# Opening a fused decoder layer block by block: one modulation piece per feature block

## The chip, the core and the metric

The kernel runs on one core of a Trainium2 chip. The metric is the device time of one execution in microseconds (us), taken as the median of several runs. TensorE (PE in the profile) multiplies matrices, VectorE (DVE), ScalarE (ACT) and GpSimd (POOL) work on tiles, and SyncE (SP) issues the transfers between HBM and the on-chip memory. The engines meet through semaphores only.

## The reference

One layer of a decoder trunk, for 2048 prompt tokens and 8 x 8 sample tokens, width 1024. A conditioning vector c gives six modulation vectors. Cut to what matters here:

```python
mod = silu(c) @ w_ada + b_ada                       # (6 * 1024) per sequence
sh1, sc1, g1, sh2, sc2, g2 = split(mod, 6)
h = x * (1 + sc1) + sh1
proj = h @ w_in                # conv parts b, c, x (256 each), gMLP u, v (512 each), pool (256)
y_a = b * conv3(c * x)                              # short gated convolution
y_b = u * (tril(w_s) @ layer_norm(v) + b_s)         # per head, chunks of 128 positions
y_c = (trailing_means(pool) - pool) @ pool_w * pool_scale
x = layer_norm(alpha * x + g1 * (concat(y_a, y_b, y_c) @ w_out))
h2 = x * (1 + sc2) + sh2
x = layer_norm(alpha * x + g2 * (relu(h2 @ w_up) ** 2 @ w_down))
```

Everything is float32. The kernel gets its precision from splitting: each operand is a high part and a low part, and a product is three matmuls (hi*hi, hi*lo, lo*hi).

## The kernel before

**Tiling.** The prompt goes through in four groups of 512 tokens (four token tiles of 128); the 64 sample tokens ride with the last group. The width of 1024 is eight feature blocks of 128, called k = 0 to 7 below. The mixer of a group reads 24 weight slabs of 512 KB: four for v (slab n holds blocks 2n and 2n+1 of w_in's v columns), twelve for the other projections F0 to F11, eight for the output. The MLP follows for all groups.

**A weight slab** is loaded by SP into one of three buffers `w_raw` (line 635). ACT copies its high part (`hi_part`, line 998), POOL subtracts for the low part (`lo_part`, line 898, two instructions), and PE may then use it (`lo_done`).

**The opening.** Before v of group 0 can be multiplied, x must be modulated. The first eight of the 24 modulation pieces (256 columns of w_ada each, 1 MB) give sc1 and sh1. Piece u = 2n holds 256 columns of sc1 (blocks 2n and 2n+1), piece u = 2n+1 the same columns of sh1. Per piece:

- `ada_product` on PE (line 1248): silu(c) times the piece, in partial sums;
- `ada_sums` on ACT (line 1002) copies them out of PSUM;
- `ada_turn` on PE (line 1265) turns them so that features lie on partitions;
- `ada_turned` on ACT (line 1014, two instructions) adds the bias and writes `modT`.

Then `x0_affine(k)` on ACT (line 1023) scales and shifts block k of x, and `x0_feature(k)` on DVE (lines 1642 and 1643) splits it into high and low part, `hA` (`x_split` counts them). x comes in four chunks of 512 KB, two blocks each. PE does v in slabs, `v_slab(0, n)`: 24 matmuls of 128x512 for two blocks and four tiles, and between two slabs the products and turns of two pieces.

**Around the opening.** DVE's queue waits for the loads of both sample states (`zstate`, `pstate`; lines 716 and 717) at line 1917, ahead of the split of block 0; the states themselves are read in the last group only. After block 7 DVE modulates and splits the sample tokens (`x0_sample`: six instructions on lines 1646, 1647, 1642, 1643), takes the statistics of v (line 1622 and on, one inverse square root), and copies the result of F0 out of PSUM (line 1756). PE runs F0, two more pieces, and then the stage "B" (line 1315, a bias product that reuses F0's bank), which waits for that copy. POOL, after the low parts of two slabs, builds small tables from `prep` (lines 907 to 914). These need `corners()` on SP: four loads of pool_w and, once w_s has landed in `prep`, eight small transfers within the on-chip memory (line 609).

Every queue is in program order. SP's order is written by hand.

Of the kernel before, what the change touches and what calls it, by code (L numbers as in the profile page):

```python
# [157 lines left out]

def ada_col(u):

    if u < ADA_FIRST:
        return (SH1 if u % 2 else SC1) * D + ADA_COLS * (u // 2)
    n = (u - ADA_FIRST) // 2
    return ((G1, G2) if is_gate(u) else (SH2, SC2))[n // 4] * D + ADA_COLS * (n % 4)


def is_gate(u):

    return u >= ADA_FIRST and u % 2 == 0
# [38 lines left out]
def tokens(t):  # L208
    return slice(P * t, P * t + rows_of(t))
# [82 lines left out]
def decoder_layer_kernel(nc, x_prompt, x_sample, x_turned, xs_turned, c_turned, conv_turned, pool_turned,  # L292
# [5 lines left out]
    with ctx:  # L298
# [5 lines left out]
        def sem(name):  # L304
            return ctx.enter_context(nc.semaphore(name))
# [118 lines left out]
        s_tab = sem("s_tab")  # L424
        gate_in = sem("gate_in")
        xs_in = sem("xs_in")
        x0_in = [sem(f"x0_in{j}") for j in range(4)]
        ada_in = [sem(f"ada_in{i}") for i in range(8)]
        ada_mm = sem("ada_mm")
        ada_row = sem("ada_row")  # L430
# [141 lines left out]
        def _(sp):  # L572
            def ada_weights(u):
                if u >= 6:
                    sp.wait_ge(ada_mm, 4 * (u - 5 if u < ADA_FIRST else u - 1))
                sp.dma_start(ada_buffer(u), w_ada[u].rearrange("p (k n) -> p k n", k=KD)
                             ).then_inc(ada_in[u % 8], 16)
# [18 lines left out]
                ada_rows_out(u - 3)  # L596
                ada_rows_load(u)

            def x0_load(j):
                sp.dma_start(x0_chunk[j], x_turned[0, j]).then_inc(x0_in[j], 16)  # L600
# [12 lines left out]

            def slab(g, free=True):
                slot = g % RAW
                if free:
                    sp.wait_ge(lo_done, g - RAW + 1)
                if g < MLP0:
                    n = g % MIX_SLABS
                    dst, src = raw[:, slot, :], w_in[n] if n < SLAB_O else w_out[n - SLAB_O]  # L620
                else:
                    kind, b, i = MLP_ORDER[g - MLP0]
                    k, B = b % BLOCKS, FACTOR_B[i] if kind == "K" else None
                    dst = raw[:, slot, :]
                    if kind == "U":
                        src = w_up[4 * k + i]
                    elif kind == "P":
                        src = w_down_v[:, 4 * k + i, :]
                    elif B >= T1:
                        src = w_mix[B - T1, k]  # L630
                    else:
                        dst = dst.rearrange("p (q n) -> p q n", q=2)
                        col = HALF if B == B22 else 0
                        src = w_pair_v[:, k, :, 0 if B == B11 else 1, col:col + HALF]
                sp.dma_start(dst, src).then_inc(raw_loaded[slot], 16)
                if g < MLP0:
                    weight_mix(g)
# [72 lines left out]
            ada_weights(0)  # L710
            sp.dma_start(tabs[:, :], tables).then_inc(s_tab, 16)
            x0_load(0)
            ada_weights(1)
            slab(0, free=False)
            sp.dma_start(prep[:, 1, :], w_s).then_inc(s_ws, 16)
            sp.dma_start(zstate[:, :, :].rearrange("p c n -> p (c n)"), conv_turned).then_inc(s_pre, 16)
            sp.dma_start(pstate[:, :, :].rearrange("p c n -> p (c n)"), pool_turned).then_inc(s_pre, 16)
            x0_load(1)
            ada_weights(2)
            ada_weights(3)  # L720
            slab(1, free=False)
            x0_load(2)
            ada_weights(4)
            ada_weights(5)
            corners()
            slab(2, free=False)
            x0_load(3)
            ada_weights(6)
            ada_weights(7)
            slab(3)  # L730
            sp.dma_start(xt[:, 4, 0:KD * ST], xs_turned).then_inc(xs_in, 16)
            for half in range(2):
                sp.dma_start(gate_tab[64 * half:64 * half + 64, :, :],
                             bcast(b_s[0].rearrange("(q two) i -> two q i", two=2)[half], 64)
                             ).then_inc(gate_in, 16)
            slab(4)
            ada_piece(8)
            slab(5)
# [130 lines left out]
        def _(pool):  # L869
# [32 lines left out]
            lo_part(0)  # L902
            lo_part(1)

            pool.wait_ge(s_corner, 16 * (4 + NB))
            v = prep[0:ST, 0, 2 * P:2 * P + HEADS * ST].rearrange("p (h i) -> p h i", h=HEADS)
            step(pool.affine_select(out=wsS[0:ST, :, :], in_=v, compare_op=ALU.is_ge, fill=0.0,
# [48 lines left out]
            for g in range(2, N_SLABS):  # L956
# [29 lines left out]
        def _(act):  # L986
# [17 lines left out]
            def ada_turned(u):  # L1004
                act.wait_ge(ada_tr, u + 1)
                bank = 1 + 2 * (u % 2)
                if is_gate(u):
                    act.activation(ada_rows(u), ps[0:1 + NB, bank, 0:ADA_COLS], ACT.Copy).then_inc(ada_T, 1)
                    return
                if u == 0:  # L1010
                    act.wait_ge(s_biasT, 1)
                k = ada_col(u) // P
                for q in range(2):
                    ins = act.activation(modT[:, k + q, :], ps[:, bank, (1 + NB) * q:(1 + NB) * (q + 1)],
                                         ACT.Identity, bias=biasT[:, k + q:k + q + 1])
                ins.then_inc(ada_T, 1)

            def x0_affine(k):
                act.wait_ge(x0_in[k // 2], 16)
                act.wait_ge(ada_T, 2 * (k // 2) + 2)  # L1020
# [124 lines left out]
            ada_sums(0)  # L1145
            hi_part(0, free=False)
            ada_sums(1)
            for n in range(4):
                ada_turned(2 * n)
                ada_turned(2 * n + 1)  # L1150
                x0_affine(2 * n)
                x0_affine(2 * n + 1)
                if n < 3:
                    ada_sums(2 * n + 2)
                    ada_sums(2 * n + 3)
                    hi_part(n + 1, free=False)

            for s in range(SUPERS):
                nt, g0 = tiles_of(s), MIX_SLABS * s
# [75 lines left out]
        def _(pe):  # L1235
# [36 lines left out]
            def v_slab(s, n):  # L1272
# [14 lines left out]
                        ins.then_inc(v_done, 1)  # L1287
                ins.then_inc(slab_used, 1)

            ada_product(1)  # L1290
            ada_turn(0)
            ada_turn(1)
            for n in range(3):
                ada_product(2 * n + 2)
                ada_product(2 * n + 3)
                ada_turn(2 * n + 2)
                ada_turn(2 * n + 3)
                v_slab(0, n)
            v_slab(0, 3)

            def fm_product(g, x, bank, nt):
                pe.wait_ge(lo_done, g + 1)
# [924 lines left out]
```

## Time and profile before

| | us |
|---|---|
| median of 3 runs | 2046.99 (2046.0 to 2047.29) |
| the profiled execution | 2046.98 |
| its span in the trace | 2045.2 |
| TensorE busy | 2010.2 (98%) |
| VectorE / ScalarE / GpSimd busy | 1433.6 / 895.0 / 1457.0 |

The profiled execution takes 1.8 us more than its span in the trace, which starts with the first instruction. A busy share is an average over the span. What the opening costs is read from the waits and the timeline of its first 64 us.

### The profile page before, as it was taken

The page shows a single profiled execution, that of the slowest core. Times are in us where ns is not written, and L with a number is a line of the kernel's source. Part 1 is how long each engine was busy: PE and PEld are TensorE (multiplying, and loading weights), DVE is VectorE, ACT ScalarE, POOL GpSimd, SP SyncE. Part 2 cuts the span into 40 slices and gives each one's busy share as a digit, 9 for nine tenths or more (in the row PEclk, how much of TensorE's full clock was granted, in tenths as well). Part 3 has the DMA queues.
Part 4 walks back from the last instruction along what each step waited for, and adds up shares of the span by engine and source line. Part 5 has one row for each costly group of instructions (what it writes and reads, how often), then busy time and mean ns, then how long its engine had stood idle before and what let it go on. Part 6 is the DMA issues. An engine that isn't in the chain of part 4 may idle for free.

```text
span 2045.2 us, 27557 instructions
## 1 busy us (share of the span) xinstructions
PE 2010.2 (98%) x10278; PEld 1688.0 (83%) x10278; DVE 1433.6 (70%) x1866; ACT 895.0 (44%) x1242; POOL 1457.0 (71%) x1117
## 2 busy tenths in 40 slices
PE   7999999999999999999999999999999999999996
PEld 5678888888987888888888888888888899999995
DVE  3556697795857355587888576888757778775786
ACT  3223222222133654456555554665454655444442
POOL 4355898863433677788888788788788876666686
PEclk9999999999999999999999999999999999999998
DMA  9687888853433544545445545434654534454341
GB/s 348 250 269 237 250 276 245 289 175 129 147 95 97 184 139 163 189 141 174 134 145 186 206 162 167 155 125 153 217 186 144 175 109 140 144 183 147 123 146 47
DMA packets 134046, 357.48 MB, mean 175 GB/s; under 512 B 12720, under 2 KB 46425, under 8 KB 130841
## 3 DMA queue, kind: packets, MB, share of 16 engines
q1 hardware_dynamic: 133049, 352.58, 52.5%
q10 hardware_dynamic: 864, 3.15, 0.5%
q8 instruction: 82, 1.34, 0.3%
q14 instruction: 51, 0.42, 0.1%
HBM read 321.22 MB, written 34.44 MB: 174 GB/s over the span
## 4 chain that ended last, share of the span: by engine, by line
PE 74%; DVE 6%; ACT 0%; issue 0%; POOL 0%; DVEq 0%; ACTq 0%; POOLq 0%
PE ps L1237 24%; PE ps L1239 24%; PE ps L1238 24%; PE ps L1454 1%; PE ps L1525 1%; DVE htmp L1810 0%; DVE mix L1643 0%; DVE acc L1805 0%; DVE acc L1804 0%; DVE hid_a L1932 0%; DVE hid_b L1932 0%; PE ps L1315 0%; DVE mix L1642 0%; DVE spl L1643 0%; DVE pair_sums L1954 0%
## 5 line engine op out<-in xcount | busy, mean ns | idle before, releaser
L898 POOL TENSOR_TENSOR w_hilo<-w_raw,w_hilo 128x512 fp32r<-128x512 f32 x890 | 1280.8, 1469 | 548.5 <-ACT w_hilo L998 548.4
L998 ACT ACTIVATE w_hilo<-w_raw 128x1024 fp32r<-128x1024 f32 x445 | 470.3, 1058 | 519.6 <-PE ps L1239 415.8
L1237 PE MATMUL ps<-hA,w_hilo 128*128 128x512 f32 (+1 forms) x1760 | 619.9, 352 | 0.8 <-DVE acc L1839 0.8
L1239 PE MATMUL ps<-hA,w_hilo 128*128 128x512 f32 (+1 forms) x1760 | 618.3, 351 | 0.0
L1238 PE MATMUL ps<-hA,w_hilo 128*128 128x512 f32 (+1 forms) x1760 | 618.2, 351 | 0.0
L1237 PEld LDWEIGHTS ps<-hA,w_hilo 128*128 128x128 f32 x1760 | 330.2, 188 | 45.2 <-issue 2.2
L1238 PEld LDWEIGHTS ps<-hA,w_hilo 128*128 128x128 f32 x1760 | 330.3, 188 | 41.6
L1239 PEld LDWEIGHTS ps<-hA,w_hilo 128*128 128x128 f32 x1760 | 330.2, 188 | 41.2
L2040 DVE TENSOR_TENSOR acc<-acc,ps 128x512 f32<-128x512 f32 x270 | 177.8, 685 | 69.5 <-PE ps L1239 66.4
L1237 PE MATMUL ps<-w_hilo,hid_a 128*128 128x512 f32 x450 | 177.8, 395 | 0.3 <-ACT more_sums L1199 0.3
L1089 ACT ACTIVATE htmp<-ps 128x512 f32<-128x512 f32 x96 | 57.4, 598 | 273.9 <-PE ps L1239 266.7
L1238 PE MATMUL ps<-w_hilo,hid_a 128*128 128x512 f32 x450 | 175.4, 390 | 0.0
L1239 PE MATMUL ps<-w_hilo,hid_a 128*128 128x512 f32 x450 | 175.4, 390 | 0.0
L1237 PE MATMUL ps<-w_hilo,hid_b 128*128 128x512 f32 x450 | 175.3, 390 | 0.0
L1239 PE MATMUL ps<-w_hilo,hid_b 128*128 128x512 f32 x450 | 175.3, 389 | 0.0
L1238 PE MATMUL ps<-w_hilo,hid_b 128*128 128x512 f32 x450 | 175.2, 389 | 0.0
L1950 DVE TENSOR_TENSOR pair_sums<-htmp 128x256 f32<-128x256 f32 x62 | 36.4, 586 | 183.9 <-ACT htmp L1099 183.6
L1237 PE MATMUL ps<-w_hilo,mix 128*128 128x512 f32 (+1 forms) x272 | 106.5, 392 | 0.6 <-DVE mix L1643 0.5
L1238 PE MATMUL ps<-w_hilo,mix 128*128 128x512 f32 (+1 forms) x272 | 106.0, 390 | 0.0
L1239 PE MATMUL ps<-w_hilo,mix 128*128 128x512 f32 (+1 forms) x272 | 105.9, 389 | 0.0
L1237 PEld LDWEIGHTS ps<-w_hilo,hid_a 128*128 128x128 f32 x450 | 84.5, 188 | 18.1 <-issue 1.9
L1238 PEld LDWEIGHTS ps<-w_hilo,hid_b 128*128 128x128 f32 x450 | 84.5, 188 | 17.9
(234 smaller groups left out, 2774.4 us busy)
## 6 DMA issues: line engine op xcount, KB each, us to landing
w_raw<-in_w_up SPq DMA_DIRECT2D x128, 512.0 KB, 3.5
w_raw<-w_mix SPq DMA_DIRECT2D x124, 512.0 KB, 3.2
w_raw<-in_w_down SPq DMA_DIRECT2D x97, 512.0 KB, 3.6
w_raw<-in_w_in SPq DMA_DIRECT2D x64, 512.0 KB, 4.8
xt<-in_w_ada SPq DMA_DIRECT2D x20, 1024.0 KB, 7.5
w_raw<-in_w_out SPq DMA_DIRECT2D x32, 512.0 KB, 4.5
xt<-x_norm SPq DMA_DIRECT2D x19, 512.0 KB, 5.3
xt<-in_w_down SPq DMA_DIRECT2D x36, 256.0 KB, 5.0
```

Source lines behind the costliest of these rows:

```text
L898: ins = pool.tensor_tensor(W[:, g % SLOTS, 1, cols], raw[:, g % RAW, cols], W[:, g % SLOTS, 0, cols], ALU.subtract)
L998: act.activation(W[:, g % SLOTS, 0, :], raw[:, g % RAW, :], ACT.Copy).then_inc(hi_done, 1)
L1089: act.activation(x[:, 0:GT], ps[:, f % 2, :], ACT.Relu).then_inc(up_read, 1)
L1237: pe.matmul(out, w_hi, x_hi, start=start, stop=False)
L1238: pe.matmul(out, w_hi, x_lo, start=False, stop=False)
L1239: return pe.matmul(out, w_lo, x_hi, start=False, stop=stop)
L1454: pe.matmul(ps[:, 2 + h, :], x, W[:, w, part, HALF * p:HALF * p + HALF], start=start and part == 0, stop=False)
L1525: ins = pe.transpose(ps[:, 2 + k % 2, P * t:P * t + P], next_rows[t][:, P * k:P * k + P], ident[:, :])
L1950: do(dve.tensor_tensor(s1, a21, a22, ALU.add))
L2040: dve.tensor_tensor(a, a, src, ALU.add).then_inc(d_evac, 1)
```

## The change

A piece now holds 128 columns of sc1 and the 128 columns of sh1 of the same block: piece k is all that block k needs. x is loaded in eight chunks of 256 KB, one per block (rows of 2 KB instead of 4 KB), each behind its piece. ACT goes block by block. PE multiplies v block by block (`v_feature`, 12 matmuls), with a piece's product ahead of each block and its turn in the block's middle. SP's order changes: the load of w_s and the two states moves behind x's block 6, `corners()` moves behind the load of `gate_tab`, just ahead of slab 4. On POOL the low parts of slabs 2 and 3 move ahead of the small tables. The bytes are the same.

```diff
+def ada_halves(u):
+    if u < ADA_FIRST:
+        return [SC1 * D + P * u, SH1 * D + P * u]
+    return [ada_col(u), ada_col(u) + P]
...
             ada_weights(0)
             sp.dma_start(tabs[:, :], tables).then_inc(s_tab, 16)
             x0_load(0)
-            ada_weights(1)
             slab(0, free=False)
-            [w_s, zstate, pstate]; x0_load(1); ada_weights(2), (3); slab(1)
-            x0_load(2); ada_weights(4), (5); corners(); slab(2)
-            x0_load(3); ada_weights(6), (7); slab(3)
+            for k in range(1, KD):
+                ada_weights(k)
+                x0_load(k)
+                if k in (2, 4):
+                    slab(k // 2, free=False)
+                elif k == 6:
+                    [w_s, zstate, pstate]; slab(3)
...
+            corners()
             slab(4)
...
             lo_part(0)
             lo_part(1)
+            lo_part(2)
+            lo_part(3)
             pool.wait_ge(s_corner, 16 * (4 + NB))
...
-            for n in range(4):
-                ada_turned(2 * n)
-                ada_turned(2 * n + 1)
-                x0_affine(2 * n)
-                x0_affine(2 * n + 1)
-                if n < 3:
-                    ada_sums(2 * n + 2)
-                    ada_sums(2 * n + 3)
-                    hi_part(n + 1, free=False)
+            for k in range(KD):
+                ada_sums(k)
+                if k == 0:
+                    hi_part(0, free=False)
+                ada_turned(k)
+                x0_affine(k)
+                if k in (2, 4, 6):
+                    hi_part(k // 2, free=False)
...
+            ada_turn(0)
             ada_product(1)
-            ada_turn(0)
             ada_turn(1)
-            for n in range(3):
-                ada_product(2 * n + 2)
-                ada_product(2 * n + 3)
-                ada_turn(2 * n + 2)
-                ada_turn(2 * n + 3)
-                v_slab(0, n)
-            v_slab(0, 3)
+            for k in range(KD):
+                if k < KD - 2:
+                    ada_product(k + 2)
+                    v_feature(k, (0, 1))
+                    ada_turn(k + 2)
+                    v_feature(k, (2, 3))
+                else:
+                    v_feature(k, range(4))
```

Brackets stand for the loads named in them.

SP's order near the start, before (`acc`, `xs` and `g1row` hold chunks of x, `xt` and `acc` pieces; `zstate` and `pstate` are the two states):

```order
L600 DMA acc<-in_x_turned 128x1024
L576 DMA xt<-in_w_ada 128x2048
L635 DMA w_raw<-in_w_in 128x1024
L715 DMA prep<-in_w_s 128x1024
L716 DMA zstate<-in_conv_turned 128x32
L717 DMA pstate<-in_pool_turned 128x240
L600 DMA xs<-in_x_turned 128x1024
```

And after, from piece 6 on:

```order
L581 DMA xt<-in_w_ada 128x2048 [waits ada_mm]
L606 DMA xs<-in_x_turned 128x512
L726 DMA prep<-in_w_s 128x1024
L727 DMA zstate<-in_conv_turned 128x32
L728 DMA pstate<-in_pool_turned 128x240
L641 DMA w_raw<-in_w_in 128x1024 [waits lo_done]
```

The two states stood fourth and fifth from here; they now come behind pieces 1 to 6, x's blocks 1 to 6, slabs 1 and 2 and w_s. DVE's order is the same in both. Its first split of x, after the change:

```order
L1599 TENSOR_SCALAR tabs<-tabs 128x8 [waits s_chain]
L1654 CAST hA<-htmp 128x512 [waits x_tmp,s_pre,s_biasT]
L1655 TENSOR_TENSOR hA<-htmp,hA 128x512 [waits s_chain]
L1654 CAST hA<-htmp 128x512 [waits x_tmp,x_split]
```

The first CAST waits for `s_pre`, the semaphore of both states, as it did before; the wait has not moved, the loads have. PE's order in the opening, before (`xt`, `acc` and `ada_early` hold pieces, `gs` the sums; 24 matmuls stand between the turns of pieces 2, 3 and the product of piece 4):

```order
L1248 MATMUL ps<-xt,siluT 32x256 x16
L1265 MATMUL ps<-sel,gs 128x9 x4
L1248 MATMUL ps<-acc,siluT 32x256 x16
L1265 MATMUL ps<-sel,gs 128x9 x4
L1237 MATMUL ps<-w_hilo,hA 128x512
...
L1239 MATMUL ps<-w_hilo,hA 128x512
L1248 MATMUL ps<-ada_early,siluT 32x256 x16
L1265 MATMUL ps<-sel,gs 128x9 x4
L1237 MATMUL ps<-w_hilo,hA 128x512
```

And after the change, from the product of piece 2 on:

```order
L1246 MATMUL ps<-acc,siluT 32x256 x8
L1235 MATMUL ps<-w_hilo,hA 128x512
L1236 MATMUL ps<-w_hilo,hA 128x512
L1237 MATMUL ps<-w_hilo,hA 128x512
L1235 MATMUL ps<-w_hilo,hA 128x512
L1236 MATMUL ps<-w_hilo,hA 128x512
L1237 MATMUL ps<-w_hilo,hA 128x512
L1263 MATMUL ps<-sel,gs 128x9 x2
L1235 MATMUL ps<-w_hilo,hA 128x512
```

A product and a turn now stand singly, and the first matmul of v follows one piece and not two. POOL's order before, from the low part of slab 1 on:

```order
L898 TENSOR_TENSOR w_hilo<-w_raw,w_hilo 128x512 [waits hi_done]
L898 TENSOR_TENSOR w_hilo<-w_raw,w_hilo 128x512
L907 AFFINE_SELECT wsS<-prep 64x512 [waits s_corner]
L910 CAST pwT<-prep 128x256 [waits s_pool0]
L911 TENSOR_TENSOR pwT<-prep,pwT 128x256 [waits s_pool0]
L914 AFFINE_SELECT wsT<-prep 128x1024 [waits s_ws,s_pool0]
L898 TENSOR_TENSOR w_hilo<-w_raw,w_hilo 128x512 [waits hi_done]
```

And after, from the low part of slab 2 on:

```order
L898 TENSOR_TENSOR w_hilo<-w_raw,w_hilo 128x512 [waits hi_done]
L898 TENSOR_TENSOR w_hilo<-w_raw,w_hilo 128x512
L898 TENSOR_TENSOR w_hilo<-w_raw,w_hilo 128x512 [waits hi_done]
L898 TENSOR_TENSOR w_hilo<-w_raw,w_hilo 128x512
L910 AFFINE_SELECT wsS<-prep 64x512 [waits s_corner]
L913 CAST pwT<-prep 128x256 [waits s_pool0]
L914 TENSOR_TENSOR pwT<-prep,pwT 128x256 [waits s_pool0]
L917 AFFINE_SELECT wsT<-prep 128x1024 [waits s_ws,s_pool0]
L898 TENSOR_TENSOR w_hilo<-w_raw,w_hilo 128x512 [waits hi_done]
```

The small tables have moved from ahead of slab 2 to just ahead of slab 4.

## Rows read from the trace of the kernel before

**Rows 1.** The page: busy time, share of span and instructions of TensorE.
```profile
PE 2010.2 (98%) x10278; PEld 1688.0 (83%) x10278; DVE 1433.6 (70%) x1866; ACT 895.0 (44%) x1242; POOL 1457.0 (71%) x1117
```

**Rows 2.** Waits of PE, 0 to 64 us: us in total, times, longest.
```profile
PE ps L1248 <- DMA xt<-in_w_ada: 8.3, 2, 6.5
PE ps L1237 <- DVE hA L1643: 1.6, 1, 1.6
```

**Rows 3.** Timeline of PE: start us, duration us, instruction, [idle before <-releaser].
```profile
6.47 1.94 PE L1248 MATMUL ps<-xt,siluT 128*32 128x256 f32 x16 [6.47 <-DMA xt<-in_w_ada]
10.27 1.94 PE L1248 MATMUL ps<-xt,siluT 128*32 128x256 f32 x16 [1.86 <-DMA xt<-in_w_ada]
...
19.53 1.93 PE L1248 MATMUL ps<-acc,siluT 128*32 128x256 f32 x16 [0.56 <-DMA acc<-in_w_ada]
21.39 1.88 PE L1265 MATMUL ps<-sel,gs 128*128 128x9 f32 x8
23.12 0.77 PE L1237 MATMUL ps<-w_hilo,hA 128*128 128x512 f32 x1
...
25.40 0.63 PE L1239 MATMUL ps<-w_hilo,hA 128*128 128x512 f32 x1
...
30.05 1.93 PE L1248 MATMUL ps<-ada_early,siluT 128*32 128x256 f32 x32
31.92 1.26 PE L1265 MATMUL ps<-sel,gs 128*128 128x9 f32 x8
33.04 0.48 PE L1237 MATMUL ps<-w_hilo,hA 128*128 128x512 f32 x1
33.36 0.39 PE L1238 MATMUL ps<-w_hilo,hA 128*128 128x512 f32 x1
...
38.34 0.39 PE L1239 MATMUL ps<-w_hilo,hA 128*128 128x512 f32 x1
...
54.48 0.39 PE L1237 MATMUL ps<-hA,w_hilo 128*128 128x512 f32 x1
...
63.07 1.09 PE L1315 MATMUL ps<-wsT,g1row 128*64 128x128 f32 x16 [0.29 <-DVE htmp L1756]
```

**Rows 4.** Timeline of ACT, same columns.
```profile
41.97 0.74 ACT L1014 ACTIVATE modT<-ps,tabs 128x9 f32<-128x9 f32 x4
42.79 1.52 ACT L1023 ACTIVATE htmp<-xs,modT 128x512 f32<-128x512 f32 x2
```

**Rows 5.** Instructions touching hA, DVE, 0 to 60 us: duration ns min/median/max.
```profile
L1642 DVE CAST hA<-htmp x8: 426/758/1395, 15.5 to 45.7; 128x512 fp32r<-128x512 f32 x8
L1643 DVE TENSOR_TENSOR hA<-htmp,hA x8: 691/693/1642, 16.0 to 47.2; 128x512 fp32r<-128x512 f32 x8
```

**Rows 6.** Timeline of DVE.
```profile
15.52 0.43 DVE L1642 CAST hA<-htmp 128x512 fp32r<-128x512 f32 x1 [8.59 <-ACT htmp L1023]
...
48.84 1.39 DVE L1646 TENSOR_TENSOR acc<-xt,modT 128x256 f32<-128x256 f32 x1
...
51.70 0.43 DVE L1646 TENSOR_TENSOR acc<-xt,modT 128x256 f32<-128x256 f32 x1
...
55.14 0.69 DVE L1643 TENSOR_TENSOR hA<-acc,hA 128x512 fp32r<-128x512 f32 x1
```

**Rows 7.** Timeline of POOL.
```profile
29.57 0.66 POOL L907 TENSOR_SCALAR_AFFINE_SELECT wsS<-prep 64x512 f32<-64x512 f32 x1 [4.02 <-DMA prep<-prep]
...
31.58 1.09 POOL L914 TENSOR_SCALAR_AFFINE_SELECT wsT<-prep 128x1024 f32<-128x1024 f32 x1
...
48.54 2.84 POOL L898 TENSOR_TENSOR w_hilo<-w_raw,w_hilo 128x512 fp32r<-128x512 f32 x2 [0.28 <-ACT w_hilo L998]
```

**Rows 8.** Timeline of SP's queue.
```profile
4.93 0.47 SPq L717 DMA_DIRECT2D pstate<-in_pool_turned  x1
...
12.85 12.37 SPq L609 DMA_DIRECT2D prep<-prep  x8
```

**Rows 9.** Transfers by form: count, KB each, median us from issue to landing.
```profile
pstate<-in_pool_turned SPq DMA_DIRECT2D x1, 120.0 KB, 8.3
```

More of the change, by code:

```diff
@@ L159, in ada_col @@
 def ada_col(u):
-    if u < ADA_FIRST:
-        return (SH1 if u % 2 else SC1) * D + ADA_COLS * (u // 2)
     n = (u - ADA_FIRST) // 2
     return ((G1, G2) if is_gate(u) else (SH2, SC2))[n // 4] * D + ADA_COLS * (n % 4)
+def ada_halves(u):
+    if u < ADA_FIRST:
+        return [SC1 * D + P * u, SH1 * D + P * u]
+    return [ada_col(u), ada_col(u) + P]
 def is_gate(u):
@@ L426, in decoder_layer_kernel @@
         xs_in = sem("xs_in")
-        x0_in = [sem(f"x0_in{j}") for j in range(4)]
+        x0_in = [sem(f"x0_in{k}") for k in range(KD)]
         ada_in = [sem(f"ada_in{i}") for i in range(8)]
@@ L597, in ada_piece, with x0_load @@
                 ada_rows_load(u)
-            def x0_load(j):
-                sp.dma_start(x0_chunk[j], x_turned[0, j]).then_inc(x0_in[j], 16)
+            def x0_load(k):
+                cols = slice(GT * (k % 2), GT * (k % 2) + GT)
+                sp.dma_start(x0_chunk[k // 2][:, cols], x_turned[0, k // 2][:, cols]).then_inc(x0_in[k], 16)
             def corners():
@@ L712, in _ @@
             x0_load(0)
-            ada_weights(1)
             slab(0, free=False)
[L715 to L730, printed above, removed]
+            for k in range(1, KD):
[4 more added lines that the diff above has]
+                elif k == 6:
+                    sp.dma_start(prep[:, 1, :], w_s).then_inc(s_ws, 16)
+                    sp.dma_start(zstate[:, :, :].rearrange("p c n -> p (c n)"), conv_turned).then_inc(s_pre, 16)
+                    sp.dma_start(pstate[:, :, :].rearrange("p c n -> p (c n)"), pool_turned).then_inc(s_pre, 16)
+                    slab(3)
             sp.dma_start(xt[:, 4, 0:KD * ST], xs_turned).then_inc(xs_in, 16)
@@ L955, in _ @@
                     gate_after[SLAB[kind, b + (kind == "U"), i]] = [(s, t) for t in ts]
-            for g in range(2, N_SLABS):
+            for g in range(4, N_SLABS):
                 lo_part(g)
@@ L1011, in ada_turned @@
                     act.wait_ge(s_biasT, 1)
[L1012 to L1015, printed above, removed]
+                for q, c in enumerate(ada_halves(u)):
+                    ins = act.activation(modT[:, c // P, :], ps[:, bank, (1 + NB) * q:(1 + NB) * (q + 1)],
+                                         ACT.Identity, bias=biasT[:, c // P:c // P + 1])
                 ins.then_inc(ada_T, 1)
             def x0_affine(k):
-                act.wait_ge(x0_in[k // 2], 16)
-                act.wait_ge(ada_T, 2 * (k // 2) + 2)
+                act.wait_ge(x0_in[k], 16)
+                act.wait_ge(ada_T, k + 1)
                 if k >= 2:
@@ L1143, in end_normal @@
                                scale=ln_end[1][0:r, t:t + 1]).then_inc(e_norm, 1)
-            ada_sums(0)
-            hi_part(0, free=False)
-            ada_sums(1)
-            for n in range(4):
-                ada_turned(2 * n)
-                ada_turned(2 * n + 1)
-                x0_affine(2 * n)
-                x0_affine(2 * n + 1)
-                if n < 3:
-                    ada_sums(2 * n + 2)
-                    ada_sums(2 * n + 3)
-                    hi_part(n + 1, free=False)
+            for k in range(KD):
[6 more added lines that the diff above has]
+                    hi_part(k // 2, free=False)
             for s in range(SUPERS):
@@ L1288, in v_slab, with v_feature @@
                 ins.then_inc(slab_used, 1)
+            def v_feature(k, tiles):
+                pe.wait_ge(lo_done, k // 2 + 1)
+                pe.wait_ge(x_split, k + 1)
+                cols = slice(512 * (k % 2), 512 * (k % 2) + 512)
+                for t in tiles:
+                    ins = mm3(ps[:, V_BANK[t], :], hA[:, 0, k, tokens(t)], hA[:, 1, k, tokens(t)],
+                              W[:, k // 2, 0, cols], W[:, k // 2, 1, cols], k == 0, k == KD - 1)
+                    if k == KD - 1 and t < 3:
+                        ins.then_inc(v_done, 1)
+                    elif k % 2 and t == 3:
+                        ins.then_inc(slab_used, 1)
+            ada_turn(0)
             ada_product(1)
-            ada_turn(0)
             ada_turn(1)
-            for n in range(3):
-                ada_product(2 * n + 2)
-                ada_product(2 * n + 3)
-                ada_turn(2 * n + 2)
-                ada_turn(2 * n + 3)
-                v_slab(0, n)
-            v_slab(0, 3)
+            for k in range(KD):
[6 more added lines that the diff above has]
+                    v_feature(k, range(4))
             def fm_product(g, x, bank, nt):
@@ L2195 @@
              "w_up": [(every, slice(P * f, P * f + P)) for f in range(4 * BLOCKS)],
-             "w_ada": [(every, slice(ada_col(u), ada_col(u) + ADA_COLS)) for u in range(N_ADA)]}
+             "w_ada": [(every, np.concatenate([np.arange(c, c + P) for c in ada_halves(u)])) for u in range(N_ADA)]}
     laid = {name: np.stack(slabs(inputs[name], p)) for name, p in parts.items()}
```

## Prediction

> **What bounds the kernel now.** I read the busy shares first, then TensorE's waits in the opening, then the opening's timeline engine by engine. TensorE is busy 98% of the span [rows 1], so a change counts where TensorE stands still or runs slowly. In the first 64 us it waits 6.5 us for the first modulation piece, 1.8 us for the next one, less for later ones, and 1.6 us for DVE's split of x [rows 2, 3]. There is also a stretch at the low clock: the first six matmuls of v start 0.456 us apart (25.40 less 23.12, over five), and 22 steps of slab 1 are 0.226 us apart (38.34 less 33.36) [rows 3]. The second is near 512 columns at 2.4 GHz, the first near 1.2 GHz.
>
> Two landmarks serve as a measure: v ends at 54.48 us, where F0 starts, and stage B starts at 63.07 [rows 3]. Behind B I find nothing that the change touches, and TensorE bounds that part, so the time moves by what B moves.
>
> **The wait whose transfer moves away.** DVE's queue waits for both state loads (`s_pre`) ahead of its first split of x. The wait stays where it is. In the kernel before it costs nothing: the pool state is issued at 4.93 us and takes 8.3 us to land [rows 8, 9], so it is there at 13.2, while the split starts at 15.52 and its wait is for ACT's affine [rows 6]. After the change both loads stand behind x's block 6.
>
> When do they land? Between the starts of the first two products the queue delivered 38 + 512 + 1024 KB in 3.80 us, 414 KB/us; between the second and the fourth 3720 KB in 9.26 us, 402 KB/us [rows 3]. Ahead of piece 1 now stand the tables, 256 KB of x, slab 0 and the piece itself, 1830 KB: 6.47 + 4.4 = 10.9 us. Behind it come six blocks of x (1536 KB), pieces 2 to 6 (5120), slabs 1 and 2 (1024), w_s (512) and the states (136): 8328 KB, 20.7 us. **The states land near 31.6 us**, at 414 KB/us near 31.0.
>
> Until then DVE splits nothing. TensorE does the products of pieces 0, 1 and 2 (the last at 14.1 us: 1280 KB behind piece 1) and stands from 16 us at v's first matmul, which waits for that split. Behind it in TensorE's queue are the turn of piece 2 and all later pieces, though their data lands meanwhile. ACT gets as far as the affine of block 1; that of block 2 needs turn 2, and slab 1's high part stands behind it. So nearly the whole opening begins at the states' landing, with all transfers far ahead.
>
> **TensorE's pace from there.** DVE's first split takes 0.43 + 0.69 us uncovered (the minima of lines 1642 and 1643) [rows 5]: v starts at 31.6 + 1.3 = 32.9.
>
> - At the high clock a product takes half of 30.05 to 31.92, 0.935 us; a turn half of 31.92 to 33.04, 0.56; twelve matmuls 2.72; a crossing between the two kinds of work 0.09 (33.36 less 33.04, less 0.226) [rows 3]. The change makes four crossings per block. One step: 4.58 us.
> - At the low clock six matmuls take 2.74 us and a turn 0.87 (half of 21.39 to 23.12) [rows 3]. TensorE has stood for 17 us, so block 0 starts low. I let the clock rise in the middle of its second half, a little later than before (there six matmuls in a row sufficed; here a turn stands between): 2.74 + 0.87 + 2.05 + 0.27 = 5.9 us, until 38.8.
> - Five steps bring 61.7 us, with the last turn's end 1.45 us before that, at 60.3. Blocks 6 and 7 add 5.4: **v ends at 67.1 us**, 12.6 us later than before. Slab 1's low part, held up by ACT, is ready near 42 us and needed at 44.6: no wait.
>
> B comes 8.30 us behind v's end if TensorE alone sets it (63.07 less 0.29 less 54.48) [rows 3], so at 75.4: 12.3 us later.
>
> **What is late next: DVE ahead of B.** B needs F0's copy, which DVE makes after the sample tokens and v's statistics. From the last instruction of `x0_sample` (55.14 + 0.69 = 55.83) to B are 7.24 us [rows 3, 6]. The chain to that point:
>
> - Last turn 60.3. ACT: half of 0.74 and half of 1.52 us [rows 4], with handovers 1.4. DVE's split: 1.1 us alone, 3.0 us with GpSimd at its side (the maxima, 1.40 and 1.64) [rows 5]; I take 1.9, since GpSimd is at its small tables then. That is 63.6.
> - `x0_sample` took 6.99 us before, with one instruction at 0.43 in a pause of GpSimd and the last at 0.69 [rows 6]. Uncovered it would be 3.0, wholly covered 8.9. GpSimd now has slab 3's low part before the tables. Turn 6 ends at 55.7, ACT is done 2.4 us later, GpSimd at 61.0 (2.84 us a slab), and the tables take 29.57 to 32.67, 3.1 us [rows 7]: 64.1. Slabs 4 to 6 follow without a pause until 72.6. Nearly all six are covered: I take 7.9, so 71.5.
>
> B then starts at 78.7, **15.6 us later** than before, 3.3 of them DVE's.
>
> The Trainium skill ("SBUF — State Buffer", Who interferes with whom) makes the port shared by VectorE and GpSimd an exclusive lock, the second one blocking fully. By that a covered instruction would cost a whole GpSimd one (half of 2.84) plus its own 0.43 us, 1.85, and B would be some 2 us later still. The row of the first sample instruction has 1.39 us [rows 6], so I go by it.
>
> **Parts that cost nothing in the sum.** The gain meant by the finer pieces, v starting after one piece, is void while DVE waits; the cover of every transfer is that wait. Slab 4 stands behind `corners()`: w_s lands near 31.3 us, the eight small transfers took 12.37 us [rows 8], so it is issued by 44 and needed at 67. Without the states' delay it would be near the edge. x in 256 KB: the Trainium skill ("DMA: Bandwidth & Descriptors", Measured) has 1 MB at 78% of the peak and 64 KB at 32%, so by an estimate at half the peak for x alone the states would land some 3 us later, and B with them. The rows show transfers of 16 KB to 1 MB queued back to back at 402 KB/us, so I take that, and keep 1 us for it in the range.
>
> **Rivals.**
>
> - TensorE sets B, because GpSimd pauses or tables end early and DVE is quick (x0_sample 3.0 us would end at 66.6, and 68.2 is where it decides: 75.4 less 7.24). Then +12.3 us: 2059.3. For it: DVE's instructions vary between 0.43 and 1.40. Against it: GpSimd's queue is full then.
> - The clock stays low for a further step, as turns and products keep coming between short groups of v. Each such step costs 12 x 0.23 + 0.93 + 0.31 = 4.0 us: 2066.7 for one, 2070.7 for two. For it: products and turns alone, 19.5 to 23.1 us, did not raise the clock [rows 3]. Against: most of each step is v.
> - The change does what it says: DVE is not held up, because the states land before the affine of block 0, at about 11 us. Then TensorE starts at 14.1 us with piece 2, step 0 is 7.9 us (with its product), v ends at 50.3, the last turn at 43.45, and by the same chain B at 61.9: 1.2 us faster, 2045.8; up to 4.5 us if TensorE sets B. It decides at about 16 us for the landing. Against it: 8 MB are ahead of the states in one queue, and the rows show the queue served in order.
>
> **How the numbers follow.** The profiled execution took 2046.98 us, 1.8 more than its span, and equals the median of 2046.99. Plus 15.6: **2062.6 us**. Chances: my forecast 0.62, TensorE sets B 0.20, low clock for longer 0.12, states in time 0.05, the rest 0.01. Range 2057.5 to 2068: down to 12.3 less 0.6 for the landing and 1.2 for an earlier clock, up to one more low step with a little less on DVE. A measurement can tell about 0.2% (4.1 us) from no change. Slower by more: 0.95; within: 0.03; faster: 0.02.
>
> **What would show it.** TensorE idle from about 16 to 33 us, released by DVE's line 1643 (or the load of pstate behind it); DVE's first CAST near 31.7 us, not 15.5; then v in groups of six without waits for pieces until about 67 us; a wait of about 3 us at B for DVE's copy; from there the same timeline as before, shifted. I am wrong if DVE's first CAST comes before 20 us; my sizes are wrong if v ends outside 65 to 69 us or B's wait is not 2 to 5 us.

## The result and the profile after

The changed kernel takes **2063.77 us** (median of 6 runs, 2062.81 to 2064.75), the kernel before 2047.14 (6 runs, 2043.77 to 2047.99). The ratio is 1.0083, 95% interval [1.0073, 1.0093]: 0.8% slower. The profiled execution took 2062.81 us, its span is 2061.1, 15.9 us more than before.

The page of the kernel after, busy time by engine, to be set against [rows 1]:

```profile
PE 2011.0 (98%) x10278; PEld 1688.3 (82%) x10278; DVE 1431.3 (69%) x1866; ACT 895.9 (43%) x1242; POOL 1455.7 (71%) x1117
```

All engines do the same work in almost the same time; what has grown is standing still. TensorE's waits after, 0 to 90 us (us in total, times, longest), against [rows 2]:

```profile
PE ps L1235 <- DVE hA L1655: 16.7, 1, 16.7
PE ps L1246 <- DMA xt<-in_w_ada: 7.8, 2, 6.5
PE ps L1327 <- DVE htmp L1768: 3.6, 1, 3.6
```

The first line is v's wait for DVE's first split of x. The kernel before has no such wait: v's first matmul followed the turns at once (23.12 us [rows 3]), and the 1.6 us of [rows 2] stand later, ahead of v's last slab (48.95 us). The third is stage B's wait for DVE's copy of F0, 0.3 us before. The same waits in TensorE's timeline after (start us, duration us, instruction, [idle before <-releaser]), against [rows 3]:

```profile
14.78 1.94 PE L1246 MATMUL ps<-acc,siluT 128*32 128x256 f32 x16
33.41 0.77 PE L1235 MATMUL ps<-w_hilo,hA 128*128 128x512 f32 x1 [16.70 <-DVE hA L1655]
...
36.11 0.86 PE L1263 MATMUL ps<-sel,gs 128*128 128x9 f32 x4
36.82 0.60 PE L1235 MATMUL ps<-w_hilo,hA 128*128 128x512 f32 x1
37.26 0.39 PE L1236 MATMUL ps<-w_hilo,hA 128*128 128x512 f32 x1
...
51.77 1.07 PE L1246 MATMUL ps<-xt,siluT 128*32 128x256 f32 x16
...
56.21 1.07 PE L1246 MATMUL ps<-xt,siluT 128*32 128x256 f32 x16
...
58.70 0.51 PE L1263 MATMUL ps<-sel,gs 128*128 128x9 f32 x4
59.06 0.49 PE L1235 MATMUL ps<-w_hilo,hA 128*128 128x512 f32 x1
...
66.16 0.50 PE L1235 MATMUL ps<-hA,w_hilo 128*128 128x512 f32 x1
...
71.84 1.93 PE L1246 MATMUL ps<-xt,siluT 128*32 128x256 f32 x32
...
78.20 1.97 PE L1327 MATMUL ps<-wsT,g1row 128*64 128x128 f32 x16 [3.58 <-DVE htmp L1768]
80.11 0.80 PE L1235 MATMUL ps<-hA,w_hilo 128*128 128x512 f32 x1
80.70 0.63 PE L1236 MATMUL ps<-hA,w_hilo 128*128 128x512 f32 x1
81.13 0.56 PE L1237 MATMUL ps<-hA,w_hilo 128*128 128x512 f32 x1
...
86.42 1.07 PE L1246 MATMUL ps<-xt,siluT 128*32 128x256 f32 x16
```

v starts at 33.41 instead of 23.12 and ends (F0's first matmul) at 66.16 instead of 54.48: +11.7 us. B starts at 78.20 instead of 63.07: +15.1. Behind B stands a thing that is not in the kernel before: B itself takes 1.97 us, not 1.09, and the matmuls behind it start 0.59 and 0.43 us apart, which is the low clock again (1.2 GHz). From B to the next modulation product are 8.22 us; before it was 6.70, from 63.07 to this row of the kernel before:

```profile
69.77 1.07 PE L1248 MATMUL ps<-xt,siluT 128*32 128x256 f32 x16
```

So the shift grows to +16.6.

DVE's timeline after, same columns, against [rows 6]:

```profile
32.12 0.43 DVE L1654 CAST hA<-htmp 128x512 fp32r<-128x512 f32 x1 [25.15 <-DMA pstate<-in_pool_turned]
...
62.32 1.20 DVE L1658 TENSOR_TENSOR acc<-xt,modT 128x256 f32<-128x256 f32 x1
...
69.30 1.67 DVE L1655 TENSOR_TENSOR hA<-acc,hA 128x512 fp32r<-128x512 f32 x1
...
77.36 0.69 DVE L1768 COPY htmp<-ps 128x512 f32<-128x512 f32 x1
```

The releaser of the first CAST is written out: the load of `pstate`. Its issue in SP's queue, and its row among the transfers (KB, us from issue to landing), against [rows 8, 9]:

```profile
17.34 1.69 SPq L728 DMA_DIRECT2D pstate<-in_pool_turned  x1
...
32.73 5.97 SPq L615 DMA_DIRECT2D prep<-prep  x8
```

```profile
pstate<-in_pool_turned SPq DMA_DIRECT2D x1, 120.0 KB, 14.7
```

SP issues it at 17.34 us, and it lands 14.7 us later at 32.0; it was 8.3 us before [rows 9]. The forecast's reading, that its 120 KB stand behind the megabytes issued before them, puts the landing at 31.6. GpSimd after, against [rows 7]:

```profile
57.16 2.62 POOL L898 TENSOR_TENSOR w_hilo<-w_raw,w_hilo 128x512 fp32r<-128x512 f32 x2 [6.22 <-ACT w_hilo L1001]
...
63.22 11.36 POOL L898 TENSOR_TENSOR w_hilo<-w_raw,w_hilo 128x512 fp32r<-128x512 f32 x8
```

From 57.16 to 74.58 us GpSimd works without a pause (a low part, the tables, then eight low parts), beside all of `x0_sample`: its six instructions on DVE (62.32 to 70.97) take 1.2 to 1.7 us each.

### The profile page after: what moved, and what is told of

It is laid out like the page before. It is cut to its first block, busy times and chain, and to the rows that moved or that the text cites. A ratio compares the mean times of both kernels' runs of the same rounds, so it can differ in the third digit from the quotient of the medians.

```text
span 2061.1 us, 27571 instructions
## 1 busy us (share of the span) xinstructions
PE 2011.0 (98%) x10278; PEld 1688.3 (82%) x10278; DVE 1431.3 (69%) x1866; ACT 895.9 (43%) x1242; POOL 1455.7 (71%) x1117
## 4 chain that ended last, share of the span: by engine, by line
PE 90%; DVE 6%; ACT 1%; issue 0%; POOL 0%; DVEq 0%; ACTq 0%; POOLq 0%
PE ps L1235 29%; PE ps L1237 28%; PE ps L1236 28%; PE ps L1466 1%; PE ps L1327 1%; PE ps L1246 1%; PE ps L1537 1%; DVE hid_a L1944 0%; DVE hid_b L1944 0%; DVE pair_sums L1966 0%; DVE pair_sums L1967 0%; DVE pair_sums L1963 0%; DVE pair_sums L1962 0%; DVE st L1634 0%; ACT hid_a L1105 0%
## 5 line engine op out<-in xcount | busy, mean ns | idle before, releaser
L1235 PEld LDWEIGHTS ps<-w_hilo,hid_a 128*128 128x128 f32 x450 | 84.5, 188 | 18.7 <-issue 2.3
L1237 PEld LDWEIGHTS ps<-w_hilo,hid_a 128*128 128x128 f32 x450 | 84.5, 188 | 18.0
```

The lines of the kernel that those rows point to most:

```text
L1235: pe.matmul(out, w_hi, x_hi, start=start, stop=False)
L1237: return pe.matmul(out, w_lo, x_hi, start=False, stop=stop)
```

## The experiments

The main theory: the whole loss comes from one wait in DVE's queue (`s_pre`), whose loads now land 19 us later. A rival: part of the loss is the finer order itself (turns and products between short groups of v, transfers of half the size, tables and corners elsewhere). Later runs ask why the gain at v's end doesn't reach the end of the kernel. Each kernel was timed against the kernel before on the same chip (medians of before: 2046.96 us for the first four below, 2046.59 for the next four, 2047.12 for the last two).

### Both state loads early again

```diff
             slab(0, free=False)
+            [zstate, pstate]
             for k in range(1, KD):
...
-                    [zstate, pstate]
```

> The changed kernel with one edit: the two state loads go back to the place behind slab 0. Theory A (the states' landing holds DVE's first split and with it the whole opening): the split starts near 11.5 us, v ends near 50, the 16.7 us wait of TensorE ahead of v is gone, and by the chain of the prediction B comes near 61.9 us. The time is 2045.8 us, or some 1.5 us more if the wait of 3 us at B lowers the clock again, as it did in the changed kernel (matmuls 430 ns apart behind B). Rival B (the finer steps are themselves the loss: more crossings, smaller transfers, SP's new order): the wait ahead of v gives way to waits for pieces or slabs, and the time stays above 2055.

Measured: 2046.62 us, ratio 1.0002 [0.9992, 1.0011]. The 0.8% is gone, and so is the wait at v. TensorE's timeline:

```profile
49.85 0.50 PE L1235 MATMUL ps<-hA,w_hilo 128*128 128x512 f32 x1
...
61.89 1.98 PE L1327 MATMUL ps<-wsT,g1row 128*64 128x128 f32 x16 [3.56 <-DVE htmp L1768]
63.80 0.80 PE L1235 MATMUL ps<-hA,w_hilo 128*128 128x512 f32 x1
...
70.18 1.07 PE L1246 MATMUL ps<-xt,siluT 128*32 128x256 f32 x16
```

v ends 4.6 us earlier than before, B starts 1.2 us earlier, and the next product 0.4 us later. Of the 4.6 us DVE's chain ahead of B takes 3.4; the low clock behind B takes 1.6, more than the rest. The place of two small loads is the whole loss; what the finer order gains at v's end is lost again behind it.

### The kernel before with its states late

```diff
-            [zstate, pstate]
             x0_load(1)
...
             slab(3)
+            [zstate, pstate]
```

> The kernel before with one edit: the two state loads stand behind slab 3, everything else as it was. Theory A: they land near 36 us, the first split starts there and not at 15.5, so v starts near 38 and not at 23.1, and the time rises by about 15 us, to 2062 (2059 to 2065), without any finer piece. Rival B (the loss is the finer steps): no change, 2047.

Measured: 2065.17 us, ratio 1.0084 [1.0069, 1.0099]. So the late loads alone, in the old coarse order, cost as much as the change did. The time is just above the range expected. The loads landed near 38.8 us, not 36, which I haven't traced further (DVE's first CAST in this kernel):

```profile
38.81 0.43 DVE L1642 CAST hA<-htmp 128x512 fp32r<-128x512 f32 x1 [31.91 <-DMA pstate<-in_pool_turned]
```

The first CAST is 6.7 us later than in the changed kernel and v's end (73.17 us) 7.0, but B (81.72) only 3.5: it waits just 0.25 us, and keeps its clock (1.09 us).

### The wait moved to where it guards something

The loads stay late; DVE's wait goes behind the sample tokens.

```diff
             tables_turned()
-            dve.wait_ge(s_pre, 32)
...
             x0_sample()
+            dve.wait_ge(s_pre, 32)
             dve.wait_ge(s_prep, 2)
```

> The changed kernel with one edit: the loads of the states stay late, but DVE waits for them behind the sample tokens' work instead of ahead of the first split. Theory A: the same as with the loads moved back, 2045.8 to 2047.5, with the states landing near 31.6 us and nobody waiting for them. If only this run is fast and not the one with the loads moved back, the early place of the loads costs something itself. Rival B: above 2055.

Measured: 2046.78 us, ratio 0.9997 [0.9988, 1.0006]. The wait at v is gone here too; 17 us come back without touching a transfer. `x0_sample` is done at 50.10 us, 4.5 earlier than with the early states, and yet B starts at 61.41, only 0.5 earlier, after a wait of 3.34. (TensorE also waited 1.33 us for a low part ahead of F0.) B itself was still mostly at the high clock here; the low clock shows right behind it, where matmuls take 0.63 to 0.80 us:

```profile
61.41 1.27 PE L1327 MATMUL ps<-wsT,g1row 128*64 128x128 f32 x16 [3.34 <-DVE htmp L1768]
```

Where DVE lost 4.0 of the 4.5 us, in DVE's timeline:

```profile
53.93 0.17 DVE L1613 TENSOR_SCALAR mv<-mv 128x4 f32<-128x4 f32 x1
54.13 1.14 DVE L1614 TENSOR_SCALAR rstd<-mv 128x4 int32<-128x4 int32 x1
55.31 1.20 DVE L1615 TENSOR_SCALAR rstd<-rstd 128x4 int32<-128x4 int32 x1
56.55 1.19 DVE L1617 TENSOR_TENSOR rtmp<-rstd 128x4 f32<-128x4 f32 x1
57.77 1.19 DVE L1618 SCALAR_TENSOR_TENSOR rtmp<-rtmp,mv 128x4 f32<-128x4 f32 x1
58.99 0.16 DVE L1619 SCALAR_TENSOR_TENSOR rstd<-rtmp,rstd 128x4 f32<-128x4 f32 x1
```

and GpSimd's at the same time:

```profile
53.94 5.00 POOL L898 TENSOR_TENSOR w_hilo<-w_raw,w_hilo 128x512 fp32r<-128x512 f32 x4 [1.20 <-ACT w_hilo L1001]
```

Instructions on 128x4 elements, 0.17 us alone, take 1.2 us while GpSimd runs its four low parts (1.25 us each). They belong to the inverse square root of v's statistics, which stands between v and F0's copy.

### The sample tokens behind B

On top of the moved wait:

```diff
                         bias_table()
+                        dve.wait_ge(ada_T, ADA_FIRST)
+                        x0_sample()
...
-            dve.wait_ge(ada_T, ADA_FIRST)
-            x0_sample()
```

> The changed kernel, wait moved as in the run before it, and x0_sample moved behind stage B's table, where VectorE stood idle for 4.9 us in the kernel before. Theory C (x0_sample, slowed by GpSimd, sets B): B follows TensorE's own pace, 8.3 us behind v's end near 50, without a wait and without a fall of the clock; 2042.5 us (2041.5 to 2043.5), 3 to 5 us under the run before it. Rival D (B waits for something else, or x0_sample turns up again behind B as a new wait for F1 or F2): within 1 us of the run before it.

Measured: 2043.32 us, ratio 0.998 [0.9971, 0.999], 3.6 us faster than before. B still waits, against what I expected, for 2.56 us (six of the 128x4 instructions are still at 1.17 to 1.30) and keeps its clock:

```profile
59.93 1.09 PE L1327 MATMUL ps<-wsT,g1row 128*64 128x128 f32 x16 [2.56 <-DVE htmp L1768]
...
66.66 1.07 PE L1246 MATMUL ps<-xt,siluT 128*32 128x256 f32 x16
```

B to the next product is 6.73 us, as before the change. Of the 3.5 us over the previous kernel, 1.5 are B's start and 1.5 the clock behind it.

### The same two edits in the kernel before

```diff
                         bias_table()
+                        dve.wait_ge(ada_T, ADA_FIRST)
+                        x0_sample()
...
-            dve.wait_ge(s_pre, 32)
...
-            dve.wait_ge(ada_T, ADA_FIRST)
-            x0_sample()
+            dve.wait_ge(s_pre, 32)
```

> The kernel before (pieces in pairs, v in slabs) with the two edits of the fourth run: DVE waits for the states behind the split of x, and x0_sample stands behind stage B's table. Theory C: in the kernel before DVE and TensorE reach B within 0.3 us of each other, so the edits bring 0.3 us or less, 2046.7 us; the 3.6 us of the fourth run are then the finer pieces' own, which only show once DVE is out of the way. Rival E (the gain of the fourth run is the edit's, in either kernel): 2043.5.

Measured: 2046.61 us, ratio 1.0004 [0.9995, 1.0013]. In the kernel before B waited 0.29 us, and no more than that was to be had: the gain of the last kernel needs the finer order as well as the edits on DVE. The profiled execution, at 2043.73 us the fastest of its 11, showed something on TensorE:

```profile
19.48 1.47 PE L1248 MATMUL ps<-acc,siluT 128*32 128x256 f32 x16 [0.55 <-DMA acc<-in_w_ada]
20.87 1.27 PE L1265 MATMUL ps<-sel,gs 128*128 128x9 f32 x8
22.00 0.48 PE L1237 MATMUL ps<-w_hilo,hA 128*128 128x512 f32 x1
```

The clock rose in the middle of the last product (1.47 us; 1.93 at the low clock in [rows 3]), ahead of any matmul of v.

### GpSimd held until the square root is done

Is GpSimd the cause of the slow 128x4 instructions? On top of the kernel with the sample tokens behind B:

```diff
             for g in range(4, N_SLABS):
+                if g == 5:
+                    pool.wait_ge(v_stats, 1)
                 lo_part(g)
```

> The fourth run's kernel, and GpSimd holds the low part of slab 5 and all behind it until DVE has sent v's statistics. In the fourth run six of DVE's thirteen 128x4 instructions took 1.17 to 1.30 us and not 0.17 while GpSimd worked on slabs 5 to 7, and B waited 2.6 us. Theory F (GpSimd's presence stretches them): all take 0.17, the copy comes right behind F0 and B starts at TensorE's own pace near 57.4, not 59.9; 2040.8 us (2040 to 2042). Rival G (they wait for semaphores or for F0): same as the fourth run, 2043.3. If holding GpSimd makes slab 5 or 6 late, TensorE waits for POOL at F1 or F2, and the gain is smaller.

Measured: 2045.45 us, ratio 0.9997 [0.9988, 1.0006]. (One of the eleven executions took 5235.64 us, which no trace explains; the ratio leaves it out, and the median without it is 2045.23.) The cause is shown: all 128x4 instructions are at 0.16 to 0.17 us, and B starts at 57.85 without a wait. But instead of the gain expected the time is 2 us worse, because GpSimd's idle time reaches SP, whose next slab loads wait for `lo_done` with modulation pieces 10 and 11 behind them. TensorE's timeline:

```profile
66.24 1.07 PE L1248 MATMUL ps<-xt,siluT 128*32 128x256 f32 x16 [1.63 <-DMA xt<-in_w_ada]
...
70.16 1.93 PE L1248 MATMUL ps<-xt,siluT 128*32 128x256 f32 x16 [2.30 <-DMA xt<-in_w_ada]
```

and the issue of piece 10 in SP's queue, 2.9 us later than the 56.80 us of the kernel without the hold:

```profile
59.66 0.43 SPq L581 DMA_DIRECT2D xt<-in_w_ada  x1
```

The second product takes 1.93 us and not 1.07: behind its wait of 2.30 us the clock is low again. From the first of the two products to the next one behind the following group (82.10 us) are 15.86 us, against 11.61 without the hold (66.66 to 78.27). Of these 4.2 us, 1.7 are the longer wait for piece 11 and some 2.5 the low clock.

### The hold, with slab 4 ahead of the corners and tables

```diff
-            corners()
             slab(4)
+            corners()
...
             lo_part(3)
+            lo_part(4)
...
-            for g in range(4, N_SLABS):
+            for g in range(5, N_SLABS):
...
                         bias_table()
+                        dve.wait_ge(s_prep, 2)
...
-            dve.wait_ge(s_prep, 2)
```

> The kernel of the run before, with slab 4 ahead of corners() on SP and its low part ahead of the small tables on GpSimd; DVE waits for the tables at B. Theory: TensorE's 0.6 us wait for GpSimd ahead of F0 goes, 2040.3 us. Rival: the tables, now behind slab 4, are late for B or for F1's slab, and it is the same or up to 2 us slower than the run before.

Measured: 2046.39 us, ratio 0.9999 [0.999, 1.0008]. B starts at 57.05, 0.8 us earlier, but the waits for the pieces remain, 1.24 and 2.15 us, and I had expected 2040.3 us. The kernels with the sample tokens behind B, with and without the hold (2045.45 and 2043.32 us), differ in nothing else, so the hold is what costs.

### The hold with the sample tokens at their old place

The kernel with only the wait moved, plus the hold on GpSimd (the edit shown above).

> The third run's kernel (wait moved, x0_sample in its old place) with GpSimd held as above and nothing else. Theory F: x0_sample partly falls into GpSimd's pause and the 128x4 instructions take 0.17, so B comes 4 to 5 us earlier than there, near 57.5, the wait falls to 1 us or less, and the clock does not fall: 2041.5 us (2040.5 to 2043). Rival: x0_sample still sets B, 2045 or more.

Measured: 2048.79 us and not 2041.5, ratio 1.0011 [1.0002, 1.0019], 2.0 us worse than without the hold. B starts at 58.72 after a wait of 0.68, 2.7 us earlier; then TensorE waits 2.75 and 0.90 us for pieces and 0.66 for a slab's low part. The product behind the first of these waits takes 1.94 us, at the low clock. GpSimd stood 8.38 us.

### The square root with its operands in PSUM

If DVE and GpSimd meet at the way to the on-chip SBUF memory, it should help to keep the operands out of it, with GpSimd free to run. On top of the kernel with the sample tokens behind B (`last_rsqrt` is the form that the kernel's end already uses; it now takes its tables as an argument):

```diff
-                scale_bias(0, 4, ln_now, v_stats, s + nt - 3)
+                if s == 0:
+                    sync()
+                    y = ps[:, 2, 24:28]
+                    last_rsqrt(0, 4, 2, y, ln_now)
+                    do(dve.tensor_copy(ln_now[1][:, 0:4], y))
+                    signal(dve.scalar_tensor_tensor(ln_now[2][:, 0:4], ln_now[0][:, 0:4, 0], -1.0, y, ALU.mult,
+                                                    ALU.mult), v_stats, 1)
+                else:
+                    scale_bias(0, 4, ln_now, v_stats, s + nt - 3)
```

> The fourth run's kernel (wait moved, x0_sample behind B), GpSimd free again, and the inverse square root of v's statistics for group 0 keeps its operands in PSUM, so that no instruction of it has two inputs in SBUF. Theory F (GpSimd and DVE get in each other's way at SBUF): the small instructions take 0.2 us each beside GpSimd's work, B starts 2.7 us behind the second piece's start as without a wait, near 57.3; the SP queue is not touched, so no piece is late; 2040.7 us (2039.7 to 2042). Rival: the slowing comes from something else than the place of the operands, they still take 1.2 us, 2043.3.

Measured: 2041.66 us, ratio 0.9977 [0.9968, 0.9986]. DVE's timeline:

```profile
50.20 0.17 DVE L1625 TENSOR_SCALAR ps<-mv 128x4 f32<-128x4 f32 x1
...
51.81 0.16 DVE L1631 SCALAR_TENSOR_TENSOR rstd<-ps,rstd 128x4 f32<-128x4 f32 x1
```

beside GpSimd:

```profile
50.33 2.55 POOL L898 TENSOR_TENSOR w_hilo<-w_raw,w_hilo 128x512 fp32r<-128x512 f32 x2 [1.24 <-ACT w_hilo L1001]
```

Every instruction of the root now takes 0.16 or 0.17 us while GpSimd works. The Trainium skill ("SBUF — State Buffer", SBUF: two separate sides) has VectorE and GpSimd share one pair of ports: whichever starts first, a GpSimd instruction or a VectorE instruction with two SBUF inputs or in a two-port mode, holds the pair for its whole length, and the other waits. The trace agrees in that a slow instruction lasts about as long as one of GpSimd's (1.2 us beside 1.25), and with at least one operand in PSUM none is slow. B starts without a wait. What is late next, against what I expected, is piece 11. TensorE's timeline of the profiled execution (2044.12 us, slower than the median):

```profile
57.56 1.09 PE L1327 MATMUL ps<-wsT,g1row 128*64 128x128 f32 x16
...
67.84 1.07 PE L1246 MATMUL ps<-xt,siluT 128*32 128x256 f32 x16 [1.98 <-DMA xt<-in_w_ada]
...
70.22 3.06 PE L1327 MATMUL ps<-wsT,v_rows 128*64 128x128 f32 x32
```

Behind that wait of 1.98 us the clock falls once more: the last row takes 1.97 us at the high clock.

### The root in PSUM and slab 4 early: the fastest

The last kernel with the SP, GpSimd and `s_prep` edits of the slab-4 kernel above, without the hold.

> The run before with slab 4 ahead of corners() on SP and its low part ahead of the small tables on GpSimd. Theory: the 0.6 us wait for GpSimd at F0 goes, 2040.1 us. Rival: tables late for B, or SP later with the pieces behind corners(); same or up to 2 us slower.

Measured: **2041.46 us** (2040.34 to 2043.13), ratio 0.9975 [0.9965, 0.9984]. It beats both kernels: 5.7 us under before and some 22 under the changed one. Against the previous kernel it can't be told apart in time (2041.66); in the profile (an execution of 2040.34 us, the fastest of its nine) F0's wait of 0.84 us is gone, that for piece 11 is halved, and behind it the clock stays high:

```profile
66.78 1.07 PE L1247 MATMUL ps<-xt,siluT 128*32 128x256 f32 x16 [0.93 <-DMA xt<-in_w_ada]
...
68.62 1.97 PE L1328 MATMUL ps<-wsT,v_rows 128*64 128x128 f32 x32
```

## Why the prediction came out as it did

The forecast was 2062.6 us; the profiled execution took 2062.81 and the median is 2063.77. That it is so close is partly luck, as errors of opposite sign met: against the forecast 15.6, B came 0.5 us early, the low clock behind it added 1.5, and 0.7 went again later, which makes 15.9. Step by step:

| step | forecast | measured |
|---|---|---|
| DVE's first split | 31.6 | 32.12 |
| product of piece 2 | 14.1 | 14.78 |
| v starts | 32.9 | 33.41 |
| one step of v at the high clock | 4.58 | 4.44 |
| last turn's end | 60.3 | 59.2 |
| v's end | 67.1 | 66.16 |
| `x0_sample` | 63.6 to 71.5 | 62.32 to 70.97 |
| B, and its wait | 78.7, 3.3 | 78.20, 3.58 |
| behind B | same timeline, +15.6 | 1.5 us more by the low clock, span +15.9 |

- **The wait whose transfer moves away: right.** The releaser in DVE's row is `pstate`, and the two kernels that separate wait and loads agree: loads early 2046.62, wait moved 2046.78, and the loads made late in the old order 2065.17. The landing by queue order at 402 KB/us was 0.4 us early (31.6 against 32.0), so the 256 KB chunks of x cost no 3 us.
- **TensorE's pace: right in mechanism, terms mis-sized.** A step is 4.44 us (51.77 to 56.21), not 4.58. What was too dear is the turn: from its start to the next matmul are 0.36 us (58.70 to 59.06), where I had 0.56 and a crossing of 0.09; the other parts of a step took a little more than I had. The clock rose after six matmuls, the turn and one more (37.26 us), some 0.8 us before the point I chose. Together v ended 0.9 us early.
- **DVE ahead of B: right in mechanism, one term mis-sized.** `x0_sample` began 1.3 us early (62.32) and took 8.65 us, not 7.9: all six instructions were covered, at 1.20 to 1.67 us each (none at the 1.85 that the forecast had set aside), since GpSimd ran its tables and then eight low parts without a gap. I had GpSimd's low parts resume at 64.1; it was 63.22. The small transfers for the tables took 5.97 us, not the 12.37 of [rows 8] that I used as a bound. From `x0_sample`'s end to B were 7.23 us (70.97 to 78.20), where I had 7.24.
- **"From there the same timeline as before, shifted": wrong.** This is the step that failed. I counted the wait at B as idle time only. Behind it TensorE's clock was low: the granted clock is 0.99 of full speed from 71.8 to 78.2 us and 0.50 from 78.2 to 80.1. So B and the first matmuls behind it took longer, 8.22 us instead of 6.70 to the next product. I had a rival for a clock that rises late in v, and none for one that falls again at B. The table shows where it happens in six kernels:

| kernel | wait at B | B to the next product |
|---|---|---|
| changed | 3.58 | 8.22 |
| states early | 3.56 | 8.29 |
| wait moved | 3.34 | 8.27 |
| sample behind B | 2.56 | 6.73 |
| before | 0.29 | 6.70 |
| before, both DVE edits | none | 6.69 |

- **Why the end is still near +15.9.** At a later modulation product the shift is 16.63 us (117.35 to 133.98), at the end of the span 15.9. Of these 0.7 us, 0.5 are a wait for DVE's split of `mix` at 434.95 us that only the kernel before has; I haven't traced the rest.
- **A reading that was wrong.** I wrote that TensorE waits less for the pieces behind the second. For the third it waits 3.03 us, in the kernel before:

```profile
17.04 1.93 PE L1248 MATMUL ps<-acc,siluT 128*32 128x256 f32 x16 [3.03 <-DMA acc<-in_w_ada]
```

The forecast's sum doesn't use it, but it matters for what the finer order gains at v's end: with the states early the third product starts at 14.97 us without a wait.

- **The rivals.** "TensorE sets B" and a further low step didn't occur. "States in time" was tested by the first experiment: B at 61.9 us as worked out, but 2046.62 rather than 2045.8, since B's wait of 3.56 us made the clock fall there too. An argument for the rival with the late clock, that products and turns alone do not raise it, does not hold in every execution: in the one shown above they did.

## What to carry to other kernels

When a load moves back in a queue, look for every wait on its semaphore, also where the data is used much later: here two small loads, moved behind 8 MB, held a wait that guarded only the last group, and moving that wait took one line and gave 17 us back. A finer start of one stage pays only as far as the next engine keeps up: the 4.6 to 5.6 us gained at v's end were nothing at the end of the kernel at first, and became 3.6 and then 5.7 once DVE's chain to the next stage was cleared of work that nobody needed yet and of contention with GpSimd. Taking the contention away by making the other engine wait moved the loss into the queue behind it. Changing where the operands lie left the queue as it was (piece 10 was issued at 57.13 us, against 56.80), and only then did the next late transfer show. And a wait is to be priced with the low clock that may follow it: 1.5 us at B in the changed kernel, which the forecast left out.

## What the runs showed of the hardware that I had not expected

- Tiny DVE instructions suffer most beside GpSimd: 128x4 elements with operands in SBUF went from 0.17 to 1.2 us, seven times as long, while DVE's 128x512 CAST went from 0.43 to 1.40. With at least one operand in PSUM they stayed at 0.16 to 0.17.
- A wait of 3.3 to 3.6 us at B was followed by the low clock, one of 2.56 was not. Ahead of each, TensorE had done two products and turns. The waits for pieces behind B show that the length alone does not decide: those of 2.30, 2.15, 2.75 and 1.98 us (the three kernels with the hold, and the root in PSUM) were each followed by the low clock, those of 1.63, 1.24 and 0.93 were not. Ahead of the one of 2.75 us stood the matmuls of F1, ahead of the other three one product and its turn. These are the waits of nine kernels, one execution of each, and not a rule.
- The moment at which the clock rises differs between executions that look alike. Before v only products and turns ran in all of these: it rose after six matmuls of v in the kernel before, after three with the root in PSUM (17.98 us), after six, a turn and one in the fastest kernel (20.53 us), and ahead of v in the kernel before with both DVE edits. Each matmul of v at the low clock costs 0.2 us, so this alone can part two executions by a microsecond or two; that it makes up the scatter of single runs (2043.88 to 2048.20 in 33 runs of the kernel before on one chip) wasn't tested.
- Eight small transfers within the on-chip memory occupied SP for 12.37 us in the kernel before and for 5.97 at their later place. Why wasn't tested.
